# Pool-map outputs in banks 4 to 7, layer norm a group later, four more split groups, and a short early read of the weights

### What does this kernel compute?

```python
h = rmsnorm(x, norm_mix)
proj = h @ w_in + b_in                  # conv_val | conv_gate | pool_in | gate_a | gate_b
ya = silu(layernorm(causal_dwconv31(val * sigmoid(gate)))) @ conv_w_out
yb = pool_branch(pool_in, pool_w, pool_scale)   # trailing means over 2/4/8/16, four maps
merged = sigmoid(gate_a) * ya + sigmoid(gate_b) * yb
x = x + merged @ mix_w_out
h = rmsnorm(x, norm_ffn)
u = causal_dwconv3(h @ ffn_w_up); a, g = split(u)
x = x + (gelu(a) * g) @ ffn_w_down
out = rmsnorm(x, norm_final)
```

### Which lines change?

Map outputs w0 to w3 move to banks 4 to 7 and the a outputs to banks 0 to 3; where a map has no earlier output in its bank, TensorE waits for the layer norm's use of banks 6 and 7 to end. Groups p6, p7, a0 and a1 become split. All steps of the layer norm come one group later. High and low halves are made one group earlier up to the mix, but not before groups b7 and p2. VectorE makes the layer norm's difference and yb ahead of a group's low halves instead of behind them. ScalarE's queue reads 64 rows of 16 numbers from the first eight groups of the weights at the start, and SyncE waits for that read after it has issued group 8.

```diff
--- before.py
+++ after.py
@@ -62,7 +62,7 @@
 
 
 NATIVE_DOWNS = [c for c in range(FT - 2) if c % 2 == 0 or c in (7, 13)]
-NATIVE = [AT[kind, c] for kind in "bp" for c in range(KT)] + [AT["x", c] for c in range(KT // 2)] + [AT["a", 0], AT["a", 1], AT["u", 5]] + [AT["d", c] for c in NATIVE_DOWNS]
+NATIVE = [AT[kind, c] for kind in "b" for c in range(KT)] + [AT["p", c] for c in range(6)] + [AT["x", c] for c in range(KT // 2)] + [AT["u", 5]] + [AT["d", c] for c in NATIVE_DOWNS]
 SPLIT = [n for n, (kind, c) in enumerate(GROUPS) if kind in "bpaoxud" and n not in NATIVE]
 NTH_SPLIT = {n: i for i, n in enumerate(SPLIT)}
 SPLIT_DOWNS = [c for c in range(FT) if AT["d", c] in NTH_SPLIT]
@@ -71,7 +71,7 @@
 RAW = 18
 RING = 13
 
-HI_AHEAD, LO_AHEAD = 9, 7
+HI_AHEAD, LO_AHEAD = 10, 8
 FR = 4
 PR = 2
 PR_LAG = 2
@@ -93,14 +93,15 @@
 POOLED_AT = [n + 4 for n in SUMS_AT]
 
 
-MEAN_BEFORE = AT["p", 0]
-DIFF_AT = AT["p", 1]
-SQUARE_AT = AT["p", 1]
-VAR_BEFORE = AT["p", 5]
-STD_AT = AT["p", 5]
-INV_AT = AT["p", 5]
-SWISH_AT = [AT["p", 6], AT["p", 7], AT["a", 0]]
-Z_AT = [AT["a", c] for c in (1, 2, 3, 4)]
+MEAN_BEFORE = AT["p", 1]
+DIFF_AT = AT["p", 2]
+SQUARE_AT = AT["p", 2]
+VAR_BEFORE = AT["p", 6]
+STD_AT = AT["p", 6]
+INV_AT = AT["p", 6]
+FIRST_HI, FIRST_LO = AT["b", KT - 1], AT["p", 2]
+SWISH_AT = [AT["p", 7], AT["a", 0], AT["a", 1]]
+Z_AT = [AT["a", c] for c in (2, 3, 4, 5)]
 YB_AT = (AT["w", 1], AT["a", KT - 1])
 SQ_SUMMED = 6
 
@@ -115,8 +116,8 @@
 HI_STEP, LO_STEP = {}, {}
 _hi, _lo = -NGROUPS, -NGROUPS
 for _i, _g in enumerate(SPLIT):
-    _hi = max(_hi, _g - lead(_g, HI_AHEAD, 3), SPLIT[_i - RING] + 1 if _i >= RING else _hi)
-    _lo = max(_lo, _g - lead(_g, LO_AHEAD, 3) + (_g > FFN_FROM + 6), _hi)
+    _hi = max(_hi, FIRST_HI, _g - lead(_g, HI_AHEAD, 3), SPLIT[_i - RING] + 1 if _i >= RING else _hi)
+    _lo = max(_lo, FIRST_LO, _g - lead(_g, LO_AHEAD, 3) + (_g > FFN_FROM + 6), _hi)
     HI_STEP[_g], LO_STEP[_g] = _hi, _lo
 
 
@@ -129,7 +130,7 @@
 OUTS = []
 for _kind, _c in GROUPS[:MIX_FROM]:
     OUTS += [("w", 2 * _c), ("w", 2 * _c + 1)] if _kind == "w" else [(_kind, _c)]
-BANK_OF = {o: i % 6 for i, o in enumerate(OUTS)}
+BANK_OF = {o: {"w": 4 + o[1], "a": o[1] % 4}.get(o[0], i % 6) for i, o in enumerate(OUTS)}
 UP_BANKS = (0, 1, 2, 3, 6, 7)
 for _kind, _c in GROUPS[MIX_FROM:]:
     if _kind in "oxu":
@@ -253,6 +254,7 @@
         hi_done, lo_done, group_done, consts = sems("hi_done", "lo_done", "group_done", "consts")
         sq_a, sq_v, n1_mean, n1_std, n1_inv, x_gained, normed, h_hi_done, h_lo_done = sems(
             "sq_a", "sq_v", "n1_mean", "n1_std", "n1_inv", "x_gained", "normed", "h_hi_done", "h_lo_done")
+        first_rows, rows_read = ctx.enter_context(nc.sbuf_tensor("first_rows", [8 * P // 16, 16], f32)), sem("rows_read")
         g0_scaled, v0_scaled, acc_summed, sq_summed, x1_sq_summed = sems(
             "g0_scaled", "v0_scaled", "acc_summed", "sq_summed", "x1_sq_summed")
         sig_table, sig_made, sig_done, glu_done, conv_a, conv_p, added = sems(
@@ -305,6 +307,8 @@
                     sp.wait_ge(added, KT)
                     sp.dma_start(gain, gain_in).then_inc(gain_loaded, 16)
                 sp.dma_start(raw_of(n), stream[n * P:(n + 1) * P, :]).then_inc(raw_loaded[n % RAW], 16)
+                if n == 8:
+                    sp.wait_ge(rows_read, 16)
                 if n == 2:
                     sp.dma_start(par[:, :], par_in).then_inc(par_loaded, 16)
             for h, done in ((1, res_v), (0, res_a)):
@@ -332,6 +336,7 @@
                 act.activation(std[:, 0:w], bank(b, 0, w), ACT.Sqrt, bias=eps[:, :]).then_inc(done, 1)
 
 
+            act.dma_start(first_rows[:, :], stream[0:8 * P:16, 0:16]).then_inc(rows_read, 16)
             act.wait_ge(consts, 2)
 
             act.activation(std[:, 0:1], eps[:, :], ACT.Sqrt).then_inc(root_ready, 1)
@@ -372,7 +377,7 @@
                     k0, k1 = QUARTERS[Z_AT.index(n + 1)]
                     if k0 == 0:
 
-                        act.wait_ge(group_done, AT["a", 1] + 1)
+                        act.wait_ge(group_done, AT["p", 5] + 1)
                     act.wait_ge(z_done, k1)
                     act.activation(z_hi[:, k0:k1, :], z[:, k0:k1, :], ACT.Copy).then_inc(z_hi_done, 1)
                 if kind in "gpba":
@@ -516,6 +521,19 @@
             vec.tensor_tensor(glu[:, 0, :], place(("v", 0), T), rstd[:, 0:T], ALU.mult).then_inc(v0_scaled, 1)
 
             for n, (kind, c) in enumerate(GROUPS[:MIX_FROM]):
+                if n == DIFF_AT:
+
+                    vec.wait_ge(ln_mean, 1)
+                    for k0, k1 in HALVES:
+                        vec.tensor_tensor(acc[:, k0:k1, :], acc[:, k0:k1, :], over_tiles(bank(STAT_BANK, 0, N), k1 - k0),
+                                          ALU.subtract).then_inc(ln_d, 1)
+                if n in YB_AT:
+
+                    for m in range(*HALVES[YB_AT.index(n)]):
+                        vec.wait_ge(group_done, AT["w", m // (KT // 2)] + 1)
+                        vec.wait_ge(sgb_done, m + 1)
+                        vec.scalar_tensor_tensor(sgb[:, m, :], place(("w", m // 2), N, m % 2 * N), par1("scale", m),
+                                                 sgb[:, m, :], ALU.mult, ALU.mult).then_inc(yb_done, 1)
                 if n in POOLED_AT:
                     g = POOLED_AT.index(n)
                     pair = slice(2 * g, 2 * g + 2)
@@ -539,25 +557,12 @@
                         vec.wait_ge(conv_a, (m + 1) * ACT_TAPS)
                         vec.wait_ge(conv_p, m + 1)
                         vec.tensor_reduce(acc[:, m, :], conv[m % CONV_BUFS], mybir.AxisListType.X, ALU.add).then_inc(added, 1)
-                if n == DIFF_AT:
-
-                    vec.wait_ge(ln_mean, 1)
-                    for k0, k1 in HALVES:
-                        vec.tensor_tensor(acc[:, k0:k1, :], acc[:, k0:k1, :], over_tiles(bank(STAT_BANK, 0, N), k1 - k0),
-                                          ALU.subtract).then_inc(ln_d, 1)
                 if n == INV_AT:
 
                     invert(N, ln_std, ln_inv)
                     vec.wait_ge(ln_inv, 1)
                     for k0, k1 in HALVES:
                         vec.tensor_tensor(acc[:, k0:k1, :], acc[:, k0:k1, :], over_tiles(rstd[:, 0:N], k1 - k0), ALU.mult).then_inc(ln_n, 1)
-                if n in YB_AT:
-
-                    for m in range(*HALVES[YB_AT.index(n)]):
-                        vec.wait_ge(group_done, AT["w", m // (KT // 2)] + 1)
-                        vec.wait_ge(sgb_done, m + 1)
-                        vec.scalar_tensor_tensor(sgb[:, m, :], place(("w", m // 2), N, m % 2 * N), par1("scale", m),
-                                                 sgb[:, m, :], ALU.mult, ALU.mult).then_inc(yb_done, 1)
                 if n in Z_AT:
 
                     k0, k1 = QUARTERS[Z_AT.index(n)]
@@ -819,7 +824,13 @@
                     output_tile(n, (kind, c), (h_hi, h_lo) if n in NTH_SPLIT else [xg], a, quarter_ready(normed) if n == 2 else None)
                     continue
                 for q in (2 * c, 2 * c + 1):
-                    pe.wait_ge(*evicted(before_in_bank((kind, q))))
+                    before = before_in_bank((kind, q))
+                    if before:
+                        pe.wait_ge(*evicted(before))
+                    else:
+
+                        pe.wait_ge(ln_std, 1)
+                        pe.wait_ge(ln_d, len(HALVES))
                     pe.wait_ge(pooled_done, q + 1)
                     for m in range(2):
                         for k in range(2):
```

### What does the profiler show before the change?

One profiled execution on the slowest core, in us unless ns is written; L12 is line 12 of the kernel. 1 busy time (PEld: TensorE's weight loads), 2 busy tenths in 40 slices (PEclk: granted clock), 3 DMA queues, 4 the chain that ended last, 5 costly groups with the idle time before them and its releaser, 6 DMA issues.

```text
span 229.0 us, 5840 instructions; the slowest of 8 cores (227.9 to 229.0 us)
## 1 busy us (share of the span) xinstructions
PE 214.5 (94%) x2296; PEld 191.1 (83%) x2304; DVE 186.6 (81%) x267; ACT 167.5 (73%) x354; POOL 103.0 (45%) x81
## 2 busy tenths in 40 slices
PE   8799999999999999399999899999999999999990
PEld 8799999999999999399998797787787677767740
DVE  0389999998715979936898989999997997899972
ACT  4287989897259999228669698779677776786773
POOL 0028999999049950013454024632363233334320
PEclk9999999999999999979999999999999999999997
DMA  7899999999999999999999999999999999993002
GB/s 145 286 299 351 338 343 330 316 331 290 340 318 356 333 337 332 308 313 314 326 351 329 329 335 319 318 322 330 346 331 343 336 303 325 302 322 139 3 0 92
DMA packets 18746, 67.45 MB, mean 295 GB/s; under 512 B 2080, under 2 KB 2080, under 8 KB 18720
## 3 DMA queue, kind: packets, MB, share of 16 engines
q1 hardware_dynamic: 18720, 67.09, 89.2%
HBM read 66.56 MB, written 0.52 MB: 293 GB/s over the span
## 4 chain that ended last, share of the span: by engine, by line
PE 46%; DVE 28%; DMA 13%; ACT 9%; issue 2%; SPq 1%; DVEq 0%; ACTq 0%
PE ps L748 19%; DVE w_lo L497 18%; DMA raw<-in_stream 13%; PE ps L751 7%; PE ps L753 6%; PE ps L752 6%; PE ps L765 5%; DVE shared L626 5%; ACT w_hi L323 3%; ACT shared L369 1%; PE ps L762 1%; PE ps L763 1%; ACT shared L454 1%; DVE shared L582 1%; DVE shared L580 1%
## 5 line engine op out<-in xcount | busy, mean ns | idle before, releaser
L497 DVE TENSOR_TENSOR w_lo<-raw,w_hi 128x1024 bf16<-128x1024 f32 x71 | 88.2, 1258 | 7.0 <-ACT w_hi L323 6.9
L323 ACT ACTIVATE w_hi<-raw 128x1024 bf16<-128x1024 f32 x71 | 74.3, 1049 | 2.9 <-DMA raw<-in_stream 2.9
L751 PE MATMUL ps<-h_lo,w_hi 128*128 128x130 bf16 x368 | 64.2, 220 | 2.0 <-DVE w_lo L497 1.2
L748 PE MATMUL ps<-xg,raw 128*128 128x160 f32 (+2 forms) x512 | 64.7, 289 | 0.0
L748 PEld LDWEIGHTS ps<-xg,raw 128*128 128x128 f32 x512 | 64.4, 190 | 0.0
L753 PE MATMUL ps<-h_hi,w_lo 128*128 128x130 bf16 x368 | 64.1, 219 | 0.0
L752 PE MATMUL ps<-h_hi,w_hi 128*128 128x130 bf16 x368 | 64.1, 219 | 0.0
L724 POOL TENSOR_TENSOR shared<-shared 128x128 f32<-128x128 f32 x22 | 26.5, 1203 | 57.8 <-DVE shared L626 29.8
L686 POOL TENSOR_TENSOR shared<-glu,par 128x2470 f32<-128x2470 f32 x8 | 38.1, 4819 | 16.4 <-DVE glu L531 16.4
L751 PEld LDWEIGHTS ps<-h_lo,w_hi 128*128 128x128 bf16 x368 | 35.7, 97 | 8.7 <-DVE w_lo L497 5.5
L752 PEld LDWEIGHTS ps<-h_hi,w_hi 128*128 128x128 bf16 x368 | 36.0, 98 | 3.8 <-issue 3.6
(11 more groups left out here) (114 smaller groups left out, 280.1 us busy)
## 6 DMA issues: line engine op xcount, KB each, us to landing
raw<-in_stream SPq DMA_DIRECT2D x124, 512.0 KB, 15.4
glu<-in_gain SPq DMA_DIRECT2D x1, 512.0 KB, 13.4
out<-sg SPq DMA_DIRECT2D x2, 256.0 KB, 2.2
head<-in_x SPq DMA_DIRECT2D x1, 352.0 KB, 3.6
par<-in_par SPq DMA_DIRECT2D x1, 328.0 KB, 10.8
head<-in_x SPq DMA_DIRECT2D x1, 320.0 KB, 5.6
```

The source lines that it names most:

```text
L323: act.activation(half_of(w_hi, n), raw_of(n), ACT.Copy).then_inc(hi_done, 1)
L497: vec.tensor_tensor(half_of(w_lo, m), raw_of(m), half_of(w_hi, m), ALU.subtract).then_inc(lo_done, 1)
L748: return nc.tensor.matmul(dst, raw_of(n)[:, j * P:(j + 1) * P], x[0], start=start, stop=stop, skip_group_check=shared)
L751: nc.tensor.matmul(dst, hi, x_lo, start=start, stop=False, skip_group_check=shared)
```

### How long did it take before?

| what | before |
|---|---|
| times of two runs, us | 231.7 and 248.44 (median 240.07) |
| profiled execution, us | 230.83, span 229.0 |
| spans of the eight cores, us | 227.9 to 229.0 |
| granted clock of TensorE, mean of a core | 0.985 to 0.992 |
| busy: PE, PEld, DVE, ACT, POOL | 94%, 83%, 81%, 73%, 45% |
| weight stream (queue q1) | 67.09 MB, 89.2% of 16 engines' span |
| DMA share in 40 slices | 9 tenths or more in slices 3 to 36, then 3, 0, 0, 2 |
| ACT waiting for the stream at L323 | 2.9 us in all |

### Faster or slower?

Run time went up by 0.84%.

| | before | changed |
|---|---|---|
| median of the runs, us | 231.84 (10 runs) | 233.75 (11 runs) |
| ratio, 95% interval | 1 | 1.0084 [1.0067, 1.0102] |
| profiled execution, us | 230.83 | 234.25 |
| spans of the eight cores, us | 227.9 to 229.0 | 229.9 to 232.5 |

The slow runs that both kernels have, of 248 to 252 us, are left out of the ratio. 233.75 us lies outside the range of 221.5 to 230.

What follows compares the result with a forecast made beforehand. TensorE was taken as the limit around the change. 3.7 + 1.7 + 1.8 - 1.2 = 6.0 us earlier at group o, from 231 us undisturbed, was given as 225.2 us, range 221.5 to 230.

Steps and rivals of the forecast that it cites:

- The pause and its clock: TensorE ahead of the first o: 3.7 us idle and about 1.7 us at the lower clock behind it both go.
- The later stages: After group o: held by TensorE and VectorE, which move along; the weight stream, ending at about 207 us, leaves them room.
- The late norm and the evictions: Layer norm a group later and only four banks for a: evictions and norm take back 1.2 us.
- Four more split groups: p6, p7, a0, a1 on TensorE: 1.4 us each where a native one takes 1.8, about 1.8 us off in all.
- The rival named in the prediction: ScalarE's in-order waits delay evictions and norm by some 8 us, TensorE waits twice: 236 us; slower by over 2% 0.07.
- The short read: ScalarE's queue reading some weights at the start: counted as nothing.

### Why was the prediction wrong?

The sum was 3.7 + 1.7 us for the pause ahead of the first o and its half-clock, plus 1.8 us for four more split groups, less 1.2 us for late evictions and a late norm: 6.0 us faster. (231 less 6.0 is 225.0, not the 225.2 that was forecast; that decides nothing.) The kernel became 1.9 us slower (231.84 to 233.75). The main cause is the layer norm a group later, which costs 5.0 us.

- **The pause and its clock (5.4 us): right.** With nothing but the maps' outputs moved to banks 4 to 7 the kernel before takes 227.03 us, 5.1 us less; the 3.7 us pause is gone from its trace and the granted clock stays at 1.00. The later stages did move along.
- **The late norm and the evictions (1.2 us): the step that failed, and the main cause.** "I let evictions and the late norm take back 1.2 us" was a guess at the size of a delay, where the program's order had to be read. Moving the layer norm's steps back, with all else as changed, takes the ratio from 1.0084 to 0.9869: with the rest of the change in place, the norm a group later costs 5.0 us, about the whole gain of the banks. At its new step VectorE's invert (one over the norm's standard deviation) stands behind a pooled product that waits for GpSimd, and starts 4 us after its input is there (78.61 and 74.4 us on core 1). With the norm moved back the input comes no earlier (75.1 us), but the invert starts at once. ScalarE has the Silus ahead of p7's eviction in its program, so the eviction is late, and TensorE stops for 4.9 us ahead of a1 and then runs at a granted clock of 0.50 from 82 to 88 us. Its last two Silus now fall between two gates and need two more table loads of 1.28 us.
- **How that was told apart.** With the invert moved to the front alone, 1.2 us came back; with the Silus put together as well, 2.7 us more (ratio 0.9916). The intervals of that run and of the one with the norm moved back (0.9869) overlap, so whether the last 1.1 us are real is open; TensorE still waits 2.5 to 3.5 us for p7's eviction on seven cores. With the a outputs shifted by two banks, so that a1 no longer follows p7, the kernel became slower (1.0161). With the split groups and halves of before, and the late norm kept, it was 1.0029, still no faster than before. So the order of the steps is what loses the time, and the wait for a bank passes the delay on to TensorE. Whether more than four banks for the a outputs would have hidden it was not tried.
- **Four more split groups (1.8 us): not gained, the second miss of the sum.** Under the late norm, undoing them with the earlier halves gained 1.3 us. With the norm in its old place, everything but the maps' banks costs 0.9869 - 0.978 = 0.9%, 2.1 us. The trace with the norm moved back shows GpSimd starting the squares' sum at 68.57 us on core 1, against 63.95 with the banks alone, since ScalarE makes, and for some of them waits for, the high halves of the new split groups ahead of the squares. TensorE waits up to 2.2 us for that sum, and on every core 2.4 to 3.0 us for the evictions of p6 and p7, whose banks a0 and a1 now take; with the maps' banks alone it has neither wait. Which of the two makes the 2.1 us was not tried.
- **The rival named in the prediction** was ScalarE waiting for the weight stream, with late evictions and two pauses. The pauses came, by another way. ScalarE's waits for the stream between 55 and 100 us did grow, from 1.4 to 2.9 us per core to 3.4 to 5.3 on seven cores. With the norm moved back they are still 3.6 to 4.8 us, and 5.0 us of time come back, so they are not what the late norm costs; and core 6, which waited only 0.6 us, has the same stop of 5.4 us ahead of a1. With the split groups and halves of before they were 4.3 to 5.7 us, so that run does not tell. They may have a part in the 2.1 us above.
- **The short read ("nothing")** was not tried alone. One core of the changed kernel waited 2.8 us for its first weights, where single cores had waited up to 2.0 before; the loss is on all eight cores.

Balance: -5.1 us for the maps' banks, +2.1 for split groups, halves, a's banks, VectorE's order and the read together, +5.0 for the late norm: +2.0 us. These are the steps between the kernel before, two runs and the changed kernel, so that they add up confirms nothing further. Against the forecast the late norm is 3.8 us worse (5.0 for 1.2), and the rest, in which 1.8 us of gain were expected, 3.9 us.

The Trainium skill says in "PSUM — Partial Sum Buffer", section "Engine vs sequencer instructions", that the queues of ScalarE, VectorE and GpSimd are strictly first in, first out. The trace agrees: VectorE stands still for 3.48 us in front of the pooled product, and for the last 2.2 us of them the invert behind it has its input.

### What carries over to other kernels?

Moving a step by one place on engines that work in program order is not a delay of one group: write down, for each engine, what now stands ahead of the step and what the step now stands ahead of, and look up when those are released. An eviction behind a waiting operation makes a PSUM bank late, and the wait is then shown at TensorE, far from its cause. Change such parts one at a time: here the maps' banks alone gave 2.2%, and the rest of the change took it back.

### What did the runs show of the hardware?

A change of ScalarE's table cost the load and little else here. On core 1 of the changed kernel the load at 86.75 us starts 0.01 us behind the end of the high half ahead of it (85.69 + 1.05), and the Silu of 88.05 us 0.02 us behind the end of the load (86.75 + 1.28), so two extra changes are 2.6 us. The Trainium skill, "ScalarE: Activation LUTs", section "Table sets: the hidden batching unit", has the rule to batch calls by set; the run with the Silus together agrees: two loads fewer, and 2.7 us less time than with the invert moved alone. The Trainium skill, "ScalarE: Activation LUTs", section "What ACT_TABLE_LOAD costs", puts a change at about 2.66 us, a load of about 1283 ns and a drain of about 1380 ns; the trace has the load at 1283 ns and no gap of that size around it, so 1.3 us is what counts here.

GpSimd was slower beside VectorE than alone. The second sum of squares took 0.73 us before, with VectorE idle, and 1.60 us in the changed kernel, with VectorE making low halves. First core 1 before, then core 1 changed:

```profile
65.06 0.73 POOL L699 TENSOR_TENSOR shared<-shared 128x260 f32<-128x260 f32 x1
```

```profile
70.49 1.60 POOL L704 TENSOR_TENSOR shared<-shared 128x260 f32<-128x260 f32 x1
```

In the other traces it takes 0.73 us on core 1 with the maps' banks alone, where VectorE is idle again, and 1.59 to 1.60 in the five runs with low halves beside it.
